# Block indicator rows: four loads beside the compression's first layer, in place of sixteen inside the projection pass

### What is the reference?

```python
score = jnp.where(valid, jnp.where(forced, jnp.inf, ps), -jnp.inf)
_, idx = lax.top_k(score, topk)                     # 16 blocks of 64 keys for each query
...
ss = jnp.einsum('bqgrd,bgqjkd->bgrqjk', qc, kg) * scale + bias_s
p_s = masked_softmax(ss, mask_s)                    # over the selected keys alone
```

### Which lines change?

The sixteen loads of 252 KB leave stage a. Stage c's SP issues four loads of 8192 columns each, after the bias tables and `band`, ahead of `QA00`. The wait for them moves from the end of stage a's SP program to TensorE's start of each `sel` pass.

```diff
@@ stage a, SP, in the loop over tiles
-                    if 4 <= tb < 20:
-                        g, cut = tb % 2, slice(2048 * (tb // 2 - 2), 2048 * (tb // 2 - 1))
-                        SP.dma_start(out=KT[64:127, g, cut], in_=indic.ap()[:, cut]).then_inc(indic_in, 16)
@@ stage a, SP, at its end
-                SP.wait_ge(indic_in, 16 * 16)
@@ stage c, SP
                 SP.dma_start(out=band[:], in_=band_in.ap()).then_inc(band_sem, 16)
+                for part in range(2):
+                    for g in range(2):
+                        cut = slice(8192 * part, 8192 * part + 8192)
+                        SP.dma_start(out=KT[64:127, g, cut], in_=indic.ap()[:, cut]).then_inc(indic_in, 16)
                 SP.dma_start(out=QA00[0:64, 0, :].rearrange("p (r q) -> p r q", r=4), ...).then_inc(qa00_in, 16)
@@ stage d, PE, scores of a sel pass
                             PE.wait_ge(b31_in_qa, 64)
+                            PE.wait_ge(indic_in, 64)
```

### What does the profiler show before the change?

How to read it: one execution, slowest core, us unless ns; L and a number is a source line. 1 busy time by engine, 2 the same in 40 slices (tenths; PEclk the granted TensorE clock), 3 DMA queues, 4 the chain that set the end, 5 groups by cost and what they waited for, 6 DMA issues and landing times.

```text
span 2800.4 us, 48866 instructions; the slowest of 8 cores (2773.2 to 2800.4 us)
## 1 busy us (share of the span) xinstructions
PE 2653.3 (95%) x16114; PEld 1447.5 (52%) x16288; DVE 939.3 (34%) x2302; ACT 1702.5 (61%) x1892; POOL 87.4 (3%) x183
## 2 busy tenths in 40 slices
PE   6998898988999999999999999999979989999998
PEld 3554454423333333333333333333357878888887
DVE  4776672035543333123132130300013553223222
ACT  4544441135788888898898989799933442233222
POOL 0000000011000000000000000000000000000000
PEclk9999999968999999999999999999989999999999
DMA  8899877644332322212100000000153443011100
GB/s 224 238 254 229 236 216 186 153 78 76 64 56 49 50 46 44 39 24 41 35 9 16 9 14 9 6 5 5 68 202 96 129 159 121 31 35 43 46 16 31
DMA packets 218573, 237.05 MB, mean 85 GB/s; under 512 B 110544, under 2 KB 193616, under 8 KB 209216
## 3 DMA queue, kind: packets, MB, share of 16 engines
q1 hardware_dynamic: 189200, 169.91, 21.3%
q0 software_dynamic: 29056, 63.85, 12.1%
q10 hardware_dynamic: 80, 0.16, 0.0%
HBM read 223.22 MB, written 73.20 MB: 106 GB/s over the span
## 4 chain that ended last, share of the span: by engine, by line
PE 84%; DMA 5%; SPq 3%; DVE 3%; issue 2%; ACT 2%; DVEq 0%; POOL 0%; ACTq 0%; POOLq 0%
PE psS L1002 22%; PE psO L1021 19%; PE pG L1387 5%; PE psS L1004 5%; PE pZ L1410 4%; PE pU L1410 4%; PE pG L1301 4%; PE pU L1387 3%; PE p_v L598 3%; PE pZ L1326 2%; DMA xq<-xb 2%; PE pU L1313 2%; PE p_st L549 2%; PE psM L1047 1%; SPq L406 1%
## 5 line engine op out<-in xcount | busy, mean ns | idle before, releaser
L957 ACT ACTIVATE PT<-psS 128x1024 bf16<-128x1024 f32 x1216 | 1170.4, 1012 | 205.7 <-PE psS L1004 177.1
L1002 PE MATMUL psS<-QA,KT 127*128 127x512 bf16 (+1 forms) x2176 | 668.4, 379 | 3.3 <-ACT PT L957 1.8
L1021 PE MATMUL psO<-PT,VAf 128*128 128x512 bf16 x2092 | 630.1, 379 | 11.5 <-DVE OT L1135 4.9
L1135 DVE CAST OT<-psO 65x512 bf16<-65x512 f32 x128 | 87.9, 687 | 850.7 <-PE psO L1021 825.1
L1021 PEld LDWEIGHTS psO<-PT,VAf 128*128 128x128 bf16 x2176 | 209.7, 97 | 271.3 <-issue 23.4
L1002 PEld LDWEIGHTS psS<-QA,KT 127*128 127x128 bf16 (+1 forms) x2176 | 153.1, 96 | 353.0 <-issue 319.6
L497 DVE SCALAR_TENSOR_TENSOR uTw<-xq,gn,rs 128x512 bf16<-128x512 f32 x256 | 172.4, 746 | 129.4 <-ACT rs L462 129.4
L453 ACT ACTIVATE WQ<-xq 128x2048 bf16<-128x2048 f32 x64 | 120.9, 1909 | 93.7 <-DMA xq<-xb 92.1
L1576 DVE TENSOR_TENSOR GH<-yT 128x512 bf16<-128x512 bf16 x128 | 54.3, 424 | 316.6 <-ACT yT L1492 316.6
L1387 PE MATMUL pG<-u,W1m 128*128 128x256 bf16 x1376 | 158.6, 273 | 0.0
L1004 PE MATMUL psS<-uTw,ident 128*128 128x512 bf16 x365 | 145.3, 398 | 0.0
(11 more groups left out here) (215 smaller groups left out, 2892.8 us busy)
## 6 DMA issues: line engine op xcount, KB each, us to landing
xq<-xb SPq DMA_DIRECT2D x64, 1024.0 KB, 8.9
w_d<-w_m POOLq DMA_DIRECT2D x64, 256.0 KB, 4.5
xoE<-xT_own SPq DMA_DIRECT2D x8, 1024.0 KB, 5.7
W1m<-w_d POOLq DMA_DIRECT2D x2, 4096.0 KB, 23.8
ht_d<-xoE SPq DMA_DIRECT2D x8, 1024.0 KB, 5.9
KT<-w_d POOLq DMA_DIRECT2D x2, 4096.0 KB, 15.3
QA<-qn_d SPq DMA_DIRECT2D x88, 64.0 KB, 2.5
xoE<-ht_d SPq DMA_DIRECT2D x5, 1024.0 KB, 5.8
```

The lines of the kernel that those rows point to most:

```text
L957: ACT.activation(probs(ps, pi), psS[q % 2][:, 0:ps.width(pi), :].rearrange("p a c -> p (a c)"), AF.Exp).then_inc(exp_done, 1)
L1002: mm = PE.matmul(psS[q % 2][:, h2, :], lhsT, rhs, start=True, stop=not biased)
L1021: mm = PE.matmul(psO[ps.idx % 2][:], v, pr[:, h2 * 512:(h2 + 1) * 512], start=(i == 0), stop=(i == ps.n - 1))
L1135: DVE.tensor_copy(OT[ps.idx % NOT][0:65, :], psO[ps.idx % 2][0:65, :]).then_inc(evacuated, 1)
```

### How fast was the old version?

| what | before |
|---|---|
| time, median of 3 runs (lowest to highest) | 2983.31 us (2800.53 to 3008.33) |
| the profiled execution's own time | 2801.92 us |
| its span, slowest core (all cores 2773.2 to 2800.4) | 2800.4 us |
| TensorE / ScalarE / VectorE busy, share of the span | 95% / 61% / 34% |
| mean DMA rate, packets | 85 GB/s, 218573 |
| DMA share, 140 to 210 us / 210 to 280 us | 0.95 / 0.92 |
| TensorE busy, 70 to 140 us / 210 to 280 us / 280 to 350 us | 69.69 / 60.54 / 62.36 us |

### What was expected?

TensorE was taken to set the pace while activations arrive, which SyncE's DMA queue and activation loads delay in stage a. 2800.5 - 12 + 5 = 2793 us; 2774 to 2820 us eight times in ten.

### Did it help?

Slower: a run takes 1.5% more time than it did.

| what | before | after |
|---|---|---|
| time, median (lowest to highest) | 2891.92 us of 4 runs (2799.82 to 3008.33) | 2843.93 us of 4 runs (2832.34 to 2847.15) |
| ratio of the undisturbed runs | | 1.0149, 95% interval 1.0100 to 1.0197 |
| profiled execution's own time / its span | 2801.92 / 2800.4 us | 2832.34 / 2830.7 us |
| stage a's end (first query matmul of stage c), mean of 8 cores / latest | 439.4 / 447.1 us | 433.7 / 439.1 us |
| stage c (to the first load of stage d), mean of 8 cores | 118.4 us | 151.9 us |

The kernel became slower, by 1.0 to 2.0%. The medians of the first row are not comparable: those of before are mixed with runs on disturbed cores, and two undisturbed ones lie at 2800 us. The last three rows are read per core from the timelines.

The account below looks back on a forecast made before the run.

Parts of the forecast that it names:

- 12 us won in the projection pass: Stage a: removing sixteen indicator loads wins 12 us of at most 23.9 us; much of the second loss remains.
- 5 us lost in stage c: Stage c: the moved bytes, beside the first layer's third and fourth block loads, delay the third block by 5 us.
- sharing the engines would delay that landing by a part of 17.7 us: Stage c: the third block lands later by part of the moved loads' estimated 17.7 us transfer; 5 us taken.
- one wait, for the third block of the first layer: Stage c: TensorE already waits 4.01 us for this block; sharing the engines was to add 5 us.
- the 17.7 us which the prediction estimated for moving 4.13 MB: Estimated transfer time of the sixteen 252 KB loads, at the 233 GB/s of the stretch in stage a.
- The 2818 us that the prediction gave as its strongest way to the other side: Stores and casts alone saturate DMA in stage a, and moved loads put their full 17.7 us before the third block.
- 9.30 us of an indicator issue in the chain of waits: Stage a, SyncE's DMA queue: one indicator issue alone was said to hold up what follows for 9.30 us.
- 23.9 us that were lost there: Stage a, 180.86 to 345.85 us: TensorE's loss against its 23.52 us pair period, the most the change could win.
- the new wait of the selected pass: First selected pass, starting at about 621 us: its new wait for the indicators should cost nothing.
- the first query tile: Stage c: now behind the indicators, it lands later but should still be there before 564 us.

### Why was the prediction wrong?

The prediction was 2793 us, from 2800.5 us less 12 us won in the projection pass plus 5 us lost in stage c. The kernel took 2832 to 2847 us, 1.0 to 2.0% more than before. Both terms were off, the second by far more.

**The main cause of the outcome is the cost in stage c: 33.5 us, not 5.** The four indicator loads run beside the loads that GpSimd's queue brings for the compression's first layer. Stage c grew from 118.4 to 151.9 us in the mean of eight cores, and TensorE's waits for that queue from 3.3 to 36.2 us, which is nearly all of it. With the same four loads, uncut, issued only after the last of those blocks had landed, stage c took 118.7 us and the waits were 4.0 us, and the kernel ran at 1.0034 of before (1.0002 to 1.0067) instead of 1.0149. It is the loading at the same time that costs, not having the rows late.

The step that failed: "sharing the engines would delay that landing by a part of 17.7 us". It held the 4.13 MB against the mean rate of the stretch in stage a and took one wait, for the third block of the first layer. The larger wait was one that it did not have: 23.4 of the 36.2 us, in the mean, were for 4 KB of position rows ahead of that block in GpSimd's queue, for which TensorE had not waited before. Three things made the cost. The first two were taken away in runs, one after the other (in the other order their shares differ, as said below), and the third is what was left:

- The cut into 63 rows. While the indicators ran, nine pieces were mostly in flight, not sixteen. With one row more, 64, the waits were 23.9 instead of 36.2 us, about 12 us less. That the awaited transfers were held by the nine loaded engines, while seven had room, fits this and is not shown: the records do not name the engine. The Trainium skill, page "DMA: Bandwidth & Descriptors", section "Why a DMA increments its semaphore by 16 and not by 1", says that such a transfer runs on the largest number of engines up to sixteen that divides its outer dimension. The traces agree: nine was the commonest number in flight for 63 rows, sixteen for 64.
- The length of the pieces. Each row piece was 16 KB, and a tiny transfer waited behind such pieces: the 4 KB of position rows, without which TensorE could not go on, took 50.6 us to land on the slowest core, against 22.6 us before. With 64 rows and 16 KB pieces the two queues moved packet for packet, 418 of SyncE's with 3.88 MB beside 436 of GpSimd's with 0.13 MB in 20 us. With 64 rows and pieces of 4 KB the waits fell from 23.9 to 17.5 us, another 6.4 us; with 63 rows and 4 KB they were 18.2 us, so the short pieces alone take away 18 of the 36.2 us, and the extra row then 0.7. The same page of the Trainium skill, section "Queues, rings and completion order", says that each engine takes turns between queues packet by packet. The 418 beside 436 packets agree with it.
- The bytes. With 64 rows and 4 KB pieces 17.5 us remain where before had 3.3: 14.2 us. That is most of the 17.7 us which the prediction estimated for moving 4.13 MB, where it took 5. The queues then shared the time evenly, 2.39 and 2.42 MB in 20 us on one core, and TensorE was already waiting for the third block before, so what ran beside that block came on top.

The 2818 us that the prediction gave as its strongest way to the other side had the bytes nearly right, and named stores and casts for the projection pass, but lacked the rows and the pieces.

**The gain in the projection pass was small, not 12 us.** The step that failed was to read 9.30 us of an indicator issue in the chain of waits as the reason for a good half of the 23.9 us that were lost there. The chain shows what stood in SyncE's queue when the queue was late, not what made it late: in the same chain issues of a store (L406) took 9.75, 9.83 and 9.70 us, and one still took 7.40 us when the indicator loads were gone. Two facts in the trace of before told it apart: nine of the sixteen loads were issued by 179 us, and up to tile 13, at 181 us, TensorE lost at most 0.1 us against its pace on any core; the losses began at tile 15, after GpSimd's load of the query weights at 183.07 us and its casts of the bias tables from 213 us on. Without the sixteen loads tiles 13 to 25 still lost 13.5 to 16.7 us, the means over the cores of the change and of four kernels that share its projection pass, against 18.4 us before: a gain of 2 to 5 us. By the end of stage a not even that is sure: in the mean of eight cores it lay at 433.7 us with the change, but at 438.3 to 440.2 us in those four, against 439.4 us before. With the casts and the load of the query weights ten tiles earlier the losses moved with them: 7.0 us at tiles 3 to 13, where there had been none, and nothing from tile 17 on.

What was right: the new wait of the selected pass costs nothing, no wait for the indicators shows in any trace, and the first query tile, 62.1 us under way on the slowest core, was there before stage d began. The sum thus stands, with its sizes replaced, at about 2800 - 3 + 33 = 2830 us, close to the profiled execution's 2832 us. Open is why the change's other three runs took 2843 to 2847 us, and why the kernel with the loads behind the blocks, whose stage d begins no later than before, had a median of 2811 us; those runs left no traces. A small part may lie late in the kernel: from the first matmul of stage d to the end the mean of eight cores is 2233.2 us before, 2235.8 with the change and 2236.9 with the loads behind the blocks, and nearly all of the difference comes after the last selected pass. With one trace of the kernel before, this is not told from its own scatter.

### What carries over to other kernels?

A transfer that is taken out of a saturated stretch wins what it alone makes late there: look whether the losses begin where it begins, before its row in the chain is believed. A transfer that is put beside another that the critical engine waits for can cost its full time and more: here 33.5 us for bytes estimated at 17.7. Look at how its rows spread over sixteen engines and at the length of its pieces, look for every small load that waits in the other queue, and issue it after the awaited ones have landed when nothing needs it sooner.

### What did the runs show of the hardware?

One row of zeros more made a load faster for its neighbours: from nine pieces in flight at most times to sixteen, and 36.2 us of waits for another queue to 23.9. With 64 rows of 16 KB pieces SyncE's queue took 94.7% of the engines' time for 20 us, and GpSimd's queue, with megabytes pending, moved 0.13 MB in it, packet for packet with the other (436 beside 418). From 17 to 35 us after the first indicator issue the counts of the two queues differ by at most 4% on each of the eight cores of that run, and with 4 KB pieces by at most 2%. There, with pieces of 4 KB on both sides, the bytes were level too, 2.42 beside 2.39 MB on the slowest core. A small load lost most: 4 KB took 22.6 us with no indicators beside it, 50.6 us beside 16 KB pieces of 63 rows, 44.1 us beside those of 64, and 28.2 us beside 4 KB pieces of 63 (each on the slowest core of its run). And sixteen loads of 63 rows took 25.9 to 39.6 us from the first issue to the last on the eight cores, where sixteen of 64 rows took 11.3 to 21.7 us.
